# Reordering the mixer's and the output projection's instructions across engines

## The edit

- TensorE: `gate(1, 2)` goes ahead of the third projection of y; the fourth projection of u goes ahead of the gates of block 2; `vproj(0)` goes ahead of `gate(3, 0)`.
- The two weight tiles of v are loaded and used after two of the four tiles of that part of the modulation, and the next part's products go between the second and third group of the spatial mixing.
- The output projection of tile 1 runs over input blocks outside and six output blocks inside.
- The second norm's sums for tile 1 come one output block earlier, those for tile 0 after one instead of three pieces of the up projection.
- ScalarE: the last gelu of u ahead of block 2's exponentials; squares of the first three RG-LRU blocks ahead of the last two of the spatial part.
- ScalarE: the prompt's second pair of blocks has its exp, squares and square roots after the up loop.

```diff
-    wseq += [win_d[4], win_d[5]] + [wada_d[u] for u in range(12, 16)] + [win_d[6], win_d[7]]
+    wseq += [win_d[4], win_d[5], wada_d[12], wada_d[13], win_d[6], win_d[7], wada_d[14], wada_d[15]]
...
-        for u in range(4):
+        for u in range(2):
             use(1)
         use(2, 4)
-        for u in range(4):
+        for u in range(6):
             use(1)
...
         def mods(i):
             bank(MODG, (v_mod, (i, 1)))
-            for u in range(*MODS[i]):
+            more(*MODS[i])
+
+        def more(u0, u1):
+            for u in range(u0, u1):
                 mod(u, MODG)
...
         gate(1, 1)
+        gate(1, 2)
         proj("y", p_y, 2)
-        gate(1, 2)
         proj("y", p_y, 3)
         mods(1)
         proj("u", p_u, 0)
         proj("u", p_u, 1)
         proj("u", p_u, 2)
+        proj("u", p_u, 3)
         gate(2, 0)
-        proj("u", p_u, 3)
         gate(2, 1)
         gate(2, 2)
-        mods(2)
+        bank(MODG, (v_mod, (2, 1)))
+        more(12, 14)
         vproj(2)
         vproj(3)
+        more(14, 16)
+        vproj(0)
         gate(3, 0)
-        vproj(0)
         gate(3, 1)
         vproj(1)
         gate(3, 2)
+        pe.wait_ge(*sgu_in.at("ws"))
+        sgu(0)
+        sgu(1)
         mods(3)
-        pe.wait_ge(*sgu_in.at("ws"))
-        for g in range(4):
-            sgu(g)
+        sgu(2)
+        sgu(3)
         sums_s()
         for c in range(4):
             sums_l(c)
...
-                if m == 0:
+                if m == 0 and t == 1:
                     pe.wait_ge(*v_oo.at(("l", k) if k < 4 else ("s", k - 4)))
...
-        for m in range(6):
-            out(1, m, range(4, 8))
-        for m in range(6):
-            out(1, m, range(4))
+        for k in (4, 5, 6, 7, 0, 1, 2, 3):
+            for m in range(6):
+                out(1, m, [k])
         for t, m in [(1, 6), (1, 7)] + [(0, m) for m in range(8)]:
             out(t, m, range(4, 8))
             out(t, m, range(4))
-            if (t, m) == (0, 2):
+            if (t, m) == (0, 1):
                 sums_n2(1, 6)
...
         up(0, 0, 1, s0)
+        sums_n2(0, 7)
         up(0, 1, 1, s0)
         up(1, 0, 1, s1)
-        sums_n2(0, 7)
         up(0, 0, 0, s0)
...
+        uu(3)
         exps(2)
         sqrts(2)
-        uu(3)
         v(2)
         v(3)
+        v(0)
         tanh(3, 0, "r")
         tanh(3, 0, "i")
-        v(0)
...
         exps(3)
         sqrts(3)
-        sq_s()
+        sq_s(0)
+        sq_s(1)
+
+        act.wait_ge(*v_lru.at((3, 2, "ix")))
+        for c in range(3):
+            sq_l(c)
+        sq_s(2)
+        sq_s(3)
         rstd("s", ("s", 3), wide(4), 512.0)
-        for c in range(4):
-            act.wait_ge(*v_ol.at(c))
-            act.activation(out=sql[:, c, :], in_=ol[:, c, :], func=AF.Square).then_inc(*a_sq.up(("l", c)))
+        sq_l(3)
         rstd(("l",), ("l", 3), wide(6), 512.0)
...
-                yield
+                yield from side.until(side.n + 1 if pair == 0 else LAST)
                 for i in range(4):
```

More of the change, by code:

```diff
@@ L970, in gelu, with sq_s, sq_l @@
             act.activation(out=dst, in_=wide(PBANK[name, m]), func=AF.Gelu_apprx_tanh).then_inc(*a_gelu.up((name, m)))
[L972 to L975, removed]
+        def sq_s(g):
+            act.wait_ge(*v_os.at(g))
+            act.activation(out=sqs[:, g, :], in_=gu[:, g, :], func=AF.Square).then_inc(*a_sq.up(("s", g)))
+        def sq_l(c):
+            act.wait_ge(*v_ol.at(c))
+            act.activation(out=sql[:, c, :], in_=ol[:, c, :], func=AF.Square).then_inc(*a_sq.up(("l", c)))
         act.wait_ge(*consts_in.at("cvec"))
```

## The computation

```python
def mixer(h, h0_fwd, h0_bwd, p):
    z = h @ p["w_in"]
    xr, yr, u, v = jnp.split(z, [LRU_WIDTH, 2 * LRU_WIDTH, 2 * LRU_WIDTH + SGU_WIDTH], axis=-1)
    xc = dw_conv(xr, p["lru_conv_w"], p["lru_conv_b"], LRU_CONV_LEFT)
    hf = rglru_direction(xc, ...)   # r, i = sigmoid(gates); a = exp(.); b = sqrt(1-a^2)*(i*xc); scan
    hb = rglru_direction(xc, ..., True)
    o_lru = jax.nn.gelu(yr) * (hf + hb)
    ...
    o_sgu = u * s.reshape(bsz, n, SGU_WIDTH)    # u, v through gelu; s mixes v over 128 positions
    o = jnp.concatenate([rms_norm(o_lru, p["g_lru"]), rms_norm(o_sgu, p["g_sgu"])], axis=-1)
    return o @ p["w_out"], hf[:, -1], hb[:, 0]

def layer(x, mod, h0_fwd, h0_bwd, p, grid):
    sh1, sc1, g1, sh2, sc2, g2 = jnp.split(mod, N_MOD, axis=-1)
    h = rms_norm(x, p["norm1"]) * (1 + sc1) + sh1
    o, hf, hb = mixer(h, h0_fwd, h0_bwd, p)
    x = x + g1 * o
    h = rms_norm(x, p["norm2"]) * (1 + sc2) + sh2
    x = x + g2 * conv_ffn(h, p, grid)           # up, depthwise conv of 3, silu gate, down
    return x, hf, hb
```

## The kernel as it stood

| what | value |
|---|---|
| median of 3 runs | 733.08 us (732.18 to 733.69) |
| the profiled execution's own time | 733.94 us |
| its span, the slowest core | 732.0 us |
| spans of the 8 cores | 728.6 to 732.0 us |
| TensorE matmul busy | 616.3 us (84%) |
| VectorE busy | 471.2 us (64%) |
| ScalarE busy | 411.1 us (56%) |
| GpSimd busy | 149.6 us (20%) |
| chain that ended last | TensorE 54%, VectorE 17%, ScalarE 13%, issue 9%, DMA 6% |

### One profiled run, no edit

One profiled execution on the slowest core, in us unless ns is written; L12 is line 12 of the kernel. 1 busy time (PEld: TensorE's weight loads), 2 busy tenths in 40 slices (PEclk: granted clock), 3 DMA queues, 4 the chain that ended last, 5 costly groups with the idle time before them and its releaser, 6 DMA issues.

```text
span 732.0 us, 9546 instructions; the slowest of 8 cores (728.6 to 732.0 us)
## 1 busy us (share of the span) xinstructions
PE 616.3 (84%) x3100; PEld 277.0 (38%) x3100; DVE 471.2 (64%) x547; ACT 411.1 (56%) x509; POOL 149.6 (20%) x181
## 2 busy tenths in 40 slices
PE   0457797869659879999977989999999999999993
PEld 0122242437314324344433434445444444344441
DVE  1256979799885459968979769930233347789214
ACT  1447688967853587756594785213223467666311
POOL 2001000110100001222233200210101027875302
PEclk9997897969669989999999999999999999999997
DMA  8997802675993513963333334799637555999913
GB/s 181 225 216 184 131 14 45 97 121 100 195 251 95 93 29 63 165 119 58 58 58 57 60 71 80 185 159 171 112 58 125 107 107 94 211 201 173 170 25 115
DMA packets 23334, 87.45 MB, mean 119 GB/s; under 512 B 2805, under 2 KB 3061, under 8 KB 22264
## 3 DMA queue, kind: packets, MB, share of 16 engines
q0 software_dynamic: 18720, 63.58, 52.6%
q1 hardware_dynamic: 4568, 23.27, 9.5%
HBM read 144.11 MB, written 6.30 MB: 205 GB/s over the span
## 4 chain that ended last, share of the span: by engine, by line
PE 54%; DVE 17%; ACT 13%; issue 9%; DMA 6%; DVEq 1%; POOL 0%; ACTq 0%; POOLq 0%
PE psum_all L745 15%; PE psum_all L794 11%; DMA sb_wring<-wada 6%; PE psum_all L890 5%; DVE ft_p L1647 4%; PE psum_all L543 3%; PE psum_all L509 3%; PE psum_all L876 3%; PE psum_all L732 2%; DVE ft_p L1650 2%; PE psum_all L677 2%; PE psum_all L853 2%; DVE ft L1586 2%; ACT ft L1197 2%; DVE x L1402 1%
## 5 line engine op out<-in xcount | busy, mean ns | idle before, releaser
L745 PE MATMUL psum_all<-h,sb_wring 128*128 128x512 bf16 x768 | 178.3, 389 | 16.0 <-DVE ft L1589 9.8
L745 PEld LDWEIGHTS psum_all<-h,sb_wring 128*128 128x128 bf16 x768 | 75.4, 99 | 115.2 <-issue 32.9
L1586 DVE SCALAR_TENSOR_TENSOR ft<-psum_all,sb_pp,ft 128x1008 f32<-128x1008 f32 x48 | 60.6, 1262 | 30.0 <-ACT ft L1197 29.8
L1197 ACT ACTIVATE ft<-psum_all,sb_pp 128x1024 f32<-128x1024 f32 x48 | 57.1, 1196 | 37.6 <-PE psum_all L745 37.6
L1589 DVE SCALAR_TENSOR_TENSOR ft<-psum_all,sb_pp,ft 128x1008 f32<-128x1008 f32 x48 | 60.8, 1267 | 5.0
L794 PE MATMUL psum_all<-hid,sb_wring 128*128 128x512 bf16 x264 | 58.8, 379 | 0.9 <-DVE hid L1576 0.9
L1647 DVE SCALAR_TENSOR_TENSOR ft_p<-psum_all,sb_pp,ft_p 128x510 f32<-128x510 f32 x48 | 35.7, 743 | 16.2 <-ACT ft_p L1258 16.2
L876 PE MATMUL psum_all<-h_p,sb_wring 128*128 128x512 bf16 x192 | 42.6, 379 | 1.4 <-DVE ft_p L1650 1.4
L358 POOL DMA_DIRECT2D sb_wring<-wup x36 | 20.0, 557 | 116.1 <-PE psum_all L677 50.9
L876 PE MATMUL psum_all<-h_p,wring 128*128 128x512 bf16 x192 | 42.2, 379 | 1.2 <-DVE ft_p L1650 1.2
L1599 DVE SCALAR_TENSOR_TENSOR xres<-psum_all,sb_modT,xres 128x1024 f32<-128x1024 f32 x8 | 10.3, 1282 | 49.1 <-PE psum_all L794 49.1
(11 more groups left out here) (195 smaller groups left out, 1058.2 us busy)
## 6 DMA issues: line engine op xcount, KB each, us to landing
sb_wring<-wup POOLq DMA_DIRECT2D x36, 512.0 KB, 6.8
sb_wring<-wada POOLq DMA_DIRECT2D x24, 512.0 KB, 13.4
x<-xs SPq DMA_DIRECT2D x4, 2048.0 KB, 17.1
sb_wring<-wdn POOLq DMA_DIRECT2D x20, 384.0 KB, 10.2
sb_wring<-win POOLq DMA_DIRECT2D x13, 512.0 KB, 9.7
wring<-wup POOLq DMA_DIRECT2D x12, 512.0 KB, 8.4
wring<-wdn POOLq DMA_DIRECT2D x12, 384.0 KB, 13.3
xres<-xs SPq DMA_DIRECT2D x4, 1024.0 KB, 19.3
```

The source lines that it names most:

```text
L745: ins = pe.matmul(ps[:, b + t, :], lhsT=wcol(s, k, h), rhs=h2[:, k, cols(t)], start=k == 0, stop=k == 7)
L1197: act.activation(out=ft[:, o, h, :], in_=wide(b), func=AF.Identity, bias=pp[:, pcols("fb", fc)], scale=pp[:, pcols("fw", 48 + fc)]).then_i ...
L1586: dve.scalar_tensor_tensor(out=sv[:, :, 1:64], in0=pv[:, :, 0:63], scalar=pp[:, pcols("fw", fc)], in1=sv[:, :, 1:64], op0=ALU.mult, op1=AL ...
```

## On the chip

About level: a run takes 0.45% less time than it did.

The changed kernel took 730.06 us (median; 728.69 to 731.07), against 733.64 us for the kernel before in the same comparison: a ratio of 0.9955, 95% interval 0.9936 to 0.9973, or about 3.3 us gained where 13.4 were forecast. One of the five runs of the kernel before, at 785.48 us, was in a slower state of the chip, and the ratio leaves it out.

The account below looks back on a forecast made before the run. It took no single engine to bound the mixer, only the wait that ends last, and TensorE later except where it idles. Five terms summed to 13.4 us, so about 719.5 us; it said 720, range 714 to 727.

Parts of the forecast that it names:

- The last scans of the RG-LRU about 2 us earlier, with late modulation tiles that eat at most this term: Mixer: v's weight tiles loaded earlier and u's third gelu ahead of the exponentials bring the last scans about 2 us earlier.
- a landing three times as long: Modulation tiles landing three times as slowly as 13.4 us would hold the last scans and all behind, to about 738 us.
- the rivals: Ways to slower, the strongest being two modulation tiles loading late beside the residual's transfers; chance of slower 0.05.
- 1.9 us from the squares of three RG-LRU blocks ahead of the other norm's factor: RG-LRU normalisation: its 1.98 us wait for rstd shrinks, as three of four squares come before the other rstd: 1.9 us.
- About 2 us from the output projection by input block, because six matmuls remain at its end instead of 21: After the last normalised block, TensorE's tail falls from 4.69 to 1.3 us; VectorE's residual additions then limit, leaving about 2.
- the second term: RG-LRU normalisation waits 1.98 us for its rstd; three of its four squares coming before the other rstd gain 1.9 us.
- 3.5 us from the second norm's sums moved ahead: TensorE's 3.31 us idle before the second norm's other tile: sums two of three up-projection pieces sooner gain about 3.5 us.
- About 4 us from the prompt's exponentials and roots behind the up loop: TensorE's 3.43 us stall and about 0.8 us slow start go; the work fits ScalarE's 10.93 us idle: about 4 us.
- Nothing from moving the gates ahead of the projections: Mixer up to the last scans: VectorE is nearly full, so moving the gates alone gives nothing.

## Afterwards

### Why the prediction was wrong

The kernel got faster, by 3.3 us where 13.4 were forecast, and 730.06 us lies outside the range of 714 to 727. What made it faster is mainly the prompt's exponentials and roots behind the up loop: that edit alone, in the kernel before, gave 728.75 us, a ratio of 0.9931. The main cause of the shortfall is a wait that the change made. Weight tiles pass through six ring slots in a fixed order, and the last two tiles of the modulation's fourth part went into slots that v's weights hold until v's last projection. So they started loading together with 2 MB of the residual and landed 12.0 and 15.6 us later, and VectorE stood 6.06 us before the last scans. With the residual's first two transfers started behind the tiles, and nothing else changed, the tiles landed in 7.0 and 10.0 us, that wait fell to 0.53 us, and the kernel took 723.56 us, a ratio of 0.9868 to the kernel before instead of 0.9955: 6.4 us.

Term by term, with stretches of the trace as medians over the cores:

- *The last scans of the RG-LRU about 2 us earlier, with late modulation tiles that eat at most this term.* This step failed. The squares ahead of these scans came 1.2 us earlier, but the way from them to the scans grew from 5.83 to 11.37 us. The danger was seen, and then judged by the median landing of all such tiles, 13.4 us; only a landing three times as long was counted as a loss. But the time at which VectorE needs the tiles was left out. VectorE was done with what stands ahead at 191.5 us (189.19 and 2.35), and the second tile started at 181.37. A landing of 13.4 us would by itself have held the scans until 195.4 (the addition came 0.67 us behind the tile's first use), 3.9 us and twice the term; the 15.6 us that were measured add the other 2.2. It belonged into the sum, not among the rivals. The 738 us named for a landing three times as long does not follow from the prediction's figures either: 26.8 us more than a landing that eats the term gives about 748.
- *1.9 us from the squares of three RG-LRU blocks ahead of the other norm's factor.* Right: the stretch from the scans to the last normalisation shrank by 2.0 us, and the wait ahead of the last normalisation is gone.
- *About 2 us from the output projection by input block, because six matmuls remain at its end instead of 21.* This step failed: the stretch from the last normalisation to the second norm grew by 2.6 us. It took TensorE to be level with VectorE. But output blocks 4 and 5 write the two banks from which VectorE reads the spatial norm's factor until all four blocks are normalised, so the loop over output blocks inside stops after four matmuls, and 44 still follow. With those two output blocks put last, the stretch fell from 25.13 to 22.83 us. The forecast also had no term for how fast TensorE goes on behind a wait: where the next 20 matmuls took 4.48 us (three cores) the stretch was 23.40 us, only 0.85 more than before; where they took 6.00 to 7.25 us (five cores) it was 24.92 to 26.17. One more cause is suggested by the rows, and no run separates it: the spatial half used to run while VectorE waited 1.98 us for the other factor, and the second term removed that wait.
- *3.5 us from the second norm's sums moved ahead.* Right in kind: the stretch between the second norm's two tiles shrank by 4.3 us. By itself it was not run.
- *About 4 us from the prompt's exponentials and roots behind the up loop.* Right: the stretch up to the down projection shrank by 5.6 us, and in the kernel before this one edit alone shortened it by 5.3 us (201.37 to 196.03) and gave 728.75 us, or 5.1 us. It is the largest gain in the change.
- *Nothing from moving the gates ahead of the projections.* Not tested by itself.

A last part came from the metric. The time is that of the slowest core; in the profiled executions the median core gained 5.4 us, the slowest 2.8. The landing of the tiles differs by core: the way from squares to scans took 9.25 to 12.35 us, where it had been 5.82 or 5.83 on every core. But that is not the main reason why core 6 was last: it lay behind the median by 0.7 us there, by 1.2 ahead of it, by 1.7 between the second norm's tiles, and by 1.4 behind the start of the down projection. Why it did is open.

On the Trainium skill: its page "DMA: Bandwidth & Descriptors" says, under "Issuing engines are not separate DMA queues", that transfers issued by different engines end up on the same 16 DMA engines and interleave there. The two traces agree: the same two tiles, started at the same moment, took 12.0 and 15.6 us beside SyncE's transfer and 7.0 and 10.0 us without it.

### What to carry to other kernels

When loads are reordered in a ring, follow each slot to its last user, note when the displaced tile can now start, what else is in flight then and when its reader is free for it, and price it by landings in that stretch, not by the run's median. The new order of matmuls gained nothing here while two of its output banks were still read by the engine that feeds it; check the banks before counting matmuls. And removing one wait can also remove the cover that other work had under it, so the terms of a sum taken from one trace need not add. No run has the residual's later transfers and the two output blocks put last together.

### What the runs showed of the hardware

The same 20 matmuls of the output projection, behind a wait of 1.05 to 1.08 us for VectorE, took 4.48, 6.00 and 7.25 us on cores 5, 6 and 7 of one execution of the changed kernel. On cores 5 and 6 they started at the same time into the span, 219.23 and 219.07 us. In the 10 us before, TensorE was busy for 5.95 and 6.01 us, at a mean granted clock of 0.68 and 0.67 of full speed. From 219 to 226 us the granted clock was 1.00 on core 5 (2.4 GHz) and 0.77 on core 6, which is a mean of the lower level (1.2 GHz, 0.50) and the full one. On core 7 it was still 0.50 between 209 and 219 us, where it ran most of them. Why the clock rose at different times on these cores no run shows. They differ by up to 2.8 us (7.25 less 4.48), so behind a wait a range should allow for that much on the slowest core.
